# Delta-rule solve of a hybrid block: a later multiply by the decay, and other places for two taps, a convolution and the next group's q and k·beta on VectorE

### What does this kernel compute?

```python
qkv = silu(causal_depthwise_conv(qkv, conv_qkv))      # 4 taps
q, k = l2norm(q), l2norm(k)
k_beta = k * beta[..., None]
a_mat = where(strict, einsum("cd,sd->cs", k_beta, k) * decay, 0)
rhs = concat([v * beta, k_beta * exp(gc)])
sol = triangular_solve(a_mat, rhs, lower, unit_diagonal)   # u, w
qk = einsum("cd,sd->cs", q, k) * decay
q_dec, k_dec, g_last = q * exp(gc), k * exp(gc[-1] - gc), exp(gc[-1])
def step(state, ...):                                  # over the chunks
    v_new = u_c - w_c @ state
    o_c = qd_c @ state + qk_c @ v_new
    state = state * gl_c + kd_c.T @ v_new
# the other branch, whose 31 taps VectorE computes between the solve's steps
u = causal_depthwise_conv(glu_a * sigmoid(glu_b), dw_w) + dw_b   # 31 taps
```

### What does the change do?

On VectorE the multiply `at = ga * dt` moves from ahead of the three multiplies by columns (`kbe`, `kd`, `vb`) to behind them, `qk = gb * dt` moves from behind `xt` to directly behind `at`, and `taps(2)` moves from behind these to ahead of the three. In the last pair of a group, `cur_q` and the next `k_beta` move from behind the first state update to ahead of it, behind the taps of level 6; and of the convolution that follows the first update two taps are done there in place of one, with the other two behind the copy of the output in place of three. TensorE's own wait for `qk` at level 1 is taken out.

```diff
--- before.py
+++ after.py
@@ -685,8 +685,6 @@
                             norm_sum(G, p - 1, l - 1)
                         pe.wait_ge(y_evac, q * 6 + l)
                         pe.wait_ge(xt_evac, q * 6 + l)
-                        if l == 1:
-                            pe.wait_ge(self.qk_sem, 1 + q + 1)
                         for u in range(4):
                             if l < LEVELS - 1:
                                 last = mm(gb[:, u, 0:P // 2], xt[:, u, :], yy[:, u, :], start=True, stop=True)
@@ -1011,10 +1009,7 @@
                         k_beta(q, g, p)
                     dve.wait_ge(egc_done, 1 + q + 1)
                     tt(qd[:], cur[:, Q, :, 2 * p * P:2 * (p + 1) * P], egc[:], ALU.mult)
-                    dve.wait_ge(dt_done, q + 1)
-                    dve.wait_ge(qk_done, q + 1)
-                    dve.wait_ge(masked, 1 + q * 7)
-                    tt(at[:], ga[:], dt[:], ALU.mult).then_inc(at_ready, 1)
+                    taps(2)
 
                     dve.wait_ge(kvt_done, 1 + q + 1)
                     def col(x):
@@ -1025,10 +1020,13 @@
                     tt(v4(kbe), v4(gc), col(self.nbecol), ALU.mult)
                     tt(v4(kd), v4(gc), col(self.kdcol), ALU.mult)
                     tt(v4(vb), v4(gd), col(self.bcol), ALU.mult).then_inc(kv_read, 1)
+                    dve.wait_ge(dt_done, q + 1)
+                    dve.wait_ge(qk_done, q + 1)
+                    dve.wait_ge(masked, 1 + q * 7)
+                    tt(at[:], ga[:], dt[:], ALU.mult).then_inc(at_ready, 1)
+                    tt(qk[:], gb[:], dt[:], ALU.mult).then_inc(self.qk_sem, 1)
                     dve.wait_ge(masked, 1 + q * 7 + 1)
                     tt(xt[:], self.ident[:].unsqueeze(1).to_broadcast([P, 4, P]), atl[0][:], ALU.subtract).then_inc(x_upd, 1)
-                    tt(qk[:], gb[:], dt[:], ALU.mult).then_inc(self.qk_sem, 1)
-                    taps(2)
                     if p > 0:
                         lo(tile_no(G, p - 1, 2 if more else 3) + 2)
                     else:
@@ -1066,6 +1064,9 @@
                             conv(G, p, 0, range(2, TAPS_S))
                         if l == 5 and p < NPAIR - 1:
                             k_beta(q + 1, g, p + 1)
+                        if l == 6 and p == NPAIR - 1 and more:
+                            cur_q(G)
+                            k_beta(q + 1, G, 0)
                     for cc in range(2):
                         dve.wait_ge(o_done, 1 + q * 2 + cc + 1)
                         for hh in range(GH):
@@ -1074,16 +1075,14 @@
                                       op0=ALU.mult, op1=ALU.add)
                         ins.then_inc(s_upd, 1)
                         if cc == 0 and more and p == 3:
-                            cur_q(G)
-                            k_beta(q + 1, G, 0)
-                            conv(G, p, 1, range(0, 1))
+                            conv(G, p, 1, range(0, 2))
                         elif cc == 0:
                             taps(3)
                             dve.wait_ge(s_upd, 1 + q * 2 + 1)
                     dve.wait_ge(o_stored, 16 + q * 16)
                     v.tensor_copy(ob[:], gc[:].rearrange(FLAT)).then_inc(o_read, 1)
                     if more and p == 3:
-                        conv(G, p, 1, range(1, TAPS_S))
+                        conv(G, p, 1, range(2, TAPS_S))
                     if p == NPAIR - 1 and not more:
                         finish(q)
```

### What does the profiler show before the change?

One profiled execution on the slowest core, in us unless ns is written; L12 is line 12 of the kernel. 1 busy time (PEld: TensorE's weight loads), 2 busy tenths in 40 slices (PEclk: granted clock), 3 DMA queues, 4 the chain that ended last, 5 costly groups with the idle time before them and its releaser, 6 DMA issues. The chain is left out here.

```text
span 2706.0 us, 41858 instructions
## 1 busy us (share of the span) xinstructions
PE 2442.2 (90%) x12411; PEld 2019.2 (75%) x12412; DVE 1797.8 (66%) x2232; ACT 1299.3 (48%) x1566; POOL 754.5 (28%) x682
## 2 busy tenths in 40 slices
PE   7989999999999999977896978599999999999990
PEld 6868887888788788865685856488888887888770
DVE  3336888788778855645744658468666787667636
ACT  3253464355346533323422224367667776667641
POOL 2002222222232211104100213344444444444432
PEclk8989999999999999988998989799999999999995
DMA  4322223322222233317455323699999999999835
GB/s 105 79 43 67 63 48 59 83 58 53 56 71 57 55 90 89 87 49 240 130 165 217 121 80 127 226 295 324 299 287 294 320 329 341 281 288 296 293 79 202
DMA packets 244147, 436.01 MB, mean 161 GB/s; under 512 B 25096, under 2 KB 149000, under 8 KB 244046
## 3 DMA queue, kind: packets, MB, share of 16 engines
q1 hardware_dynamic: 211198, 350.70, 40.8%
q0 software_dynamic: 32848, 83.96, 11.9%
HBM read 370.88 MB, written 97.71 MB: 173 GB/s over the span
## 5 line engine op out<-in xcount | busy, mean ns | idle before, releaser
L59 PE MATMUL dn_pj<-x_hi,dn_hi 128*128 128x512 f32 x1024 | 431.9, 422 | 1.8 <-PEq L84 1.8
L61 PE MATMUL dn_pj<-x_hi,dn_lo 128*128 128x512 f32 x1024 | 405.6, 396 | 0.0
L1003 DVE SCALAR_TENSOR_TENSOR uc_half<-u_in,par,uc_half 128x512 f32<-128x512 f32 x480 | 395.6, 824 | 13.1
L60 PE MATMUL dn_pj<-x_lo,dn_hi 128*128 128x512 f32 x1024 | 403.5, 394 | 0.0
L59 PE MATMUL gu_ps<-e_hi,xg_hi 128*128 (+1 forms) x752 | 311.1, 414 | 0.0
L2421 DVE TENSOR_TENSOR e_lo<-e_raw,e_hi (+1 forms) x128 | 292.5, 2286 | 21.5 <-ACT e_hi L2360 21.3
L61 PE MATMUL gu_ps<-e_hi,xg_lo 128*128 (+1 forms) x752 | 295.2, 393 | 0.0
L60 PE MATMUL gu_ps<-e_lo,xg_hi 128*128 (+1 forms) x752 | 294.3, 391 | 0.0
L2360 ACT ACTIVATE e_hi<-e_raw (+1 forms) x128 | 245.1, 1917 | 44.6 <-PEq L84 34.2
L1141 POOL TENSOR_TENSOR a_lvl<-a_t,lvl_mask 128x512 f32<-128x512 f32 x112 | 156.3, 1412 | 291.6 <-PE dn_a L679 227.2
L61 PEld LDWEIGHTS dn_pj<-x_hi,dn_lo 128*128 128x128 f32 x1024 | 194.8, 190 | 44.8
(11 more groups left out here) (372 smaller groups left out, 5224.6 us busy)
## 6 DMA issues: line engine op xcount, KB each, us to landing
e_raw<-in_w_gate_e_dram SPq DMA_DIRECT2D x128, 512.0 KB, 5.4
e_raw<-in_w_up_e_dram SPq DMA_DIRECT2D x128, 512.0 KB, 7.7
e_raw<-in_w_down_e_dram SPq DMA_DIRECT2D x128, 512.0 KB, 8.0
dn_raw<-in_w_in_dram SPq DMA_DIRECT2D x64, 512.0 KB, 8.8
gate_rows<-qkv_next SPq DMA_DIRECT2D x16, 512.0 KB, 2.7
br_raw<-in_w_oa_dram SPq DMA_DIRECT2D x16, 512.0 KB, 4.4
br_gate<-gate_rows SPq DMA_DIRECT2D x32, 256.0 KB, 4.5
br_raw<-in_w_ob_dram SPq DMA_DIRECT2D x16, 512.0 KB, 4.1
```

Of the source, the lines that this page charges most:

```text
L59: nc.tensor.matmul(out, w_hi, x_hi, start=first, stop=False)
L60: nc.tensor.matmul(out, w_hi, x_lo, start=False, stop=False)
L61: return nc.tensor.matmul(out, w_lo, x_hi, start=False, stop=last)
L1003: ins = stt(out=uc[:], in0=u_in[:, t:t + HALF], scalar=w, in1=uc[:], op0=ALU.mult, op1=ALU.add)
```

### What were the times without the change?

| what | value |
|---|---|
| time, median of 3 runs | 2707.61 us (2707.3 to 2708.83) |
| profiled execution: its own time | 2707.61 us |
| its span | 2706.0 us |
| TensorE busy in the span | 2442.2 us (90%) |
| VectorE busy | 1797.8 us (66%) |
| ScalarE busy | 1299.3 us (48%) |
| GpSimd busy | 754.5 us (28%) |
| from 200 to 1190 us (the solves): TensorE busy | 958.04 of 990 us |
| the same stretch: VectorE busy | 755.46 of 990 us |
| TensorE waits for the state update, 12 times | 12.6 us |
| TensorE waits for ScalarE's V tile before the V transposes, 3 times | 8.9 us |

### What happened to the run time?

Slower: a run takes 2.8% more time than it did.

The changed kernel took 2782.09 us, the median of 4 runs (2779.45 to 2784.71), and the kernel before 2707.45 us beside it: a ratio of 1.0279, with a 95% interval of 1.0263 to 1.0294. It is 74.6 us slower, and the forecast range ended at 2768.

The account below looks back on a forecast made before the run. TensorE was taken as the bound, almost without a gap. Added waits of 25 us in nine solves, 10 in seven and 2 at group changes gave 37; slow clock added 6, making 43: 2750 us, range 2730 to 2768.

Parts of the forecast that it names:

- The mechanism: Before TensorE's first transpose of inv_t: taps and multiplies delay a_t, and GpSimd's mask, about 1.4 us, is no longer hidden.
- slow matmuls: Behind the new TensorE waits: granted clock 0.53, about 1.4 us lost each; half of nine waits, some 6 us.
- the nine solves without slack: At the first transpose of inv_t: TensorE waits 2.4 to 3.1 us more in each, about 25 us.
- the seven other solves: First solves of the four groups and the last group: 1 to 1.6 us slack, about 1.4 lost each, 10 us.
- The end of the groups: Three group changes: qkv_cur (1.22) and beta_bc (0.7) precede the first state update; convolution ends 0.7 us later; 2 us in all.
- The forecast's way to a faster kernel: Solves and group changes: taps fill idle VectorE, mask finds cover, 8.9 us of V waits vanish; 2699 us; chance of faster 0.06.

### Why was the prediction right in its direction and too small?

The forecast was 2750 us, in a range of 2730 to 2768; the changed kernel took 2782.09 us against 2707.45.

The mechanism held, and three terms of the sum were too small. Two slips carried most of the miss: slow matmuls were counted for only half of the nine solves without slack, the second to fourth of the first three groups (6 us forecast, 22 measured over the whole stage), and the seven other solves were taken to have slack that they lacked or lost (10 us forecast, 20 measured). The end of the groups was put at 2 us and took about 6 of TensorE's waits.

**The main cause.** The multiply that forms `at` was put behind the three column multiplies that used to hide GpSimd's first mask. The first inverse `xt` needs that mask, and TensorE transposes `xt` with nothing left to do ahead of it. So the mask stands open in the chain: the wait before these transposes rose from 0.3 us in one solve to 38.6 us over all 16, to which the taps ahead of `at` add. With this part alone (and `qk` directly behind `at`) the kernel took 2749.77 us against 2706.49 beside it (43.3 us more), and with this part alone undone 2741.39 against 2782.09 (40.7 us less). It is the largest part, over half of the 74.6 us. Undone, it gave back 21 us of TensorE's idle time and 18 us of busy time: in these nine solves TensorE still waited 1.25 to 1.64 us in place of 2.6, but the granted clock over the 4 us from the transposes on was 1.00 in place of 0.57 to 0.64.

**The mechanism and the wait were read rightly.** The forecast put TensorE's extra wait at 2.4 to 3.1 us in each of nine solves, from a chain of q_decayed, two taps, three multiplies, `at`, one mask and `xt`; it was 2.58 to 2.60 in each of these nine, and the chain from q_decayed to the end of `xt` grew from 4.46 to 7.44 us. `xt` itself took 1.73 us beside GpSimd's next mask, where it had taken 1.45; with `at` put back ahead of the taps, and GpSimd waiting for `xt` in place of masking, it took 0.68. The Trainium skill, "SBUF — State Buffer", in "SBUF: two separate sides", says that VectorE and GpSimd share one pair of ports that one instruction holds to its end, and that an operation of VectorE with two inputs in SBUF can stand behind one of GpSimd: the trace agrees, with 1.73 against 0.68 us for the same operation.

**The clock was the term most in error.** The forecast let half of the nine waits be followed by slow matmuls, for 6 us in all. Measured, the same matmuls of the stage kept TensorE busy some 22 us longer, 986.66 us in place of 964.42. The half had no row behind it: the granted clock over the next 4 us was 0.57 to 0.64 behind all nine waits, and 0.50 to 0.58 in four of the seven other solves. The price of one such stretch, 1.4 us, was near. One solve took 65.03 us at a mean clock of 0.97, where it had taken 61.20 at 1.00; of the 3.8 us, 1.6 are busy time (61.13 in place of 59.52) and 2.2 idle time. With one projection step of TensorE moved ahead of the transposes of the changed kernel, the wait fell to 1.64 us or less in the nine solves, the clock behind it was 1.00, and the time was 2760.53 us: 11.8 us less busy time and 9.2 us less idle time. The Trainium skill, "TensorE: Matmul & The Clock Gate", Part 1, says that the clock has two levels, 1.2 and 2.4 GHz, and follows how busy the engine was; the granted clock of 0.50 to 0.64 behind the waits, and of 1.00 behind the same transposes before the change, agree with that.

**The other seven solves lost twice what was forecast.** They were given 1 to 1.6 us of slack and a loss of 10 us in all. Their waits, before the transposes and for v_beta, came to some 20 us (38.6 less the nine times 2.59, plus 4.6 for v_beta). The first solves of the first three groups had hardly any slack: TensorE waited 3.03, 2.07 and 2.06 us there. In the last group the step left out was a transfer: the first tap overwrites the buffer that is being stored, and VectorE stood idle until the store had landed, 8.6 us in three solves. With `at` alone moved, the taps in their old place, TensorE waited only 0.74 us in each of these three. Before, the tap stood behind the multiplies and none of it was seen. With the taps alone moved, the kernel took 2738.02 us against 2706.49, 31.5 us more; TensorE waited 21.3 us for v_beta in that run, 6.7 of it in the last group, where VectorE stood idle for the store for 7.4 us.

**The end of the group was mis-sized.** The forecast had 2 us in all, with 0.7 us for the next k·beta; it takes 1.66 us there. It did so in the kernel before at all three group changes (1.66 to 1.67 us), and 0.7 is what it takes inside a group (0.68 to 0.69). The wait for the state grew by 1.22 + 1.66, that is 2.9 us, three times (12.6 to 21.3 us), and the wait for V gave back only 2.9 in all (8.9 to 6.0). With this part alone the kernel took 2718.04 us against 2706.49, 11.6 us more. The profile of that run shows 6.3 us of it in the stage. The profiled executions differ by 8.7 us (2716.27 and 2707.61) where the medians differ by 11.6; what makes up the 2.4 us outside the stage stays open.

**The forecast's way to a faster kernel did not come about.** It rested on the taps filling idle time and the V wait vanishing. The taps do fill the gap before the transposes of K and V land (0.24 us of idle VectorE in a solve with `at` alone moved), but they are serial with everything behind them, and of the 8.9 us two thirds stayed.

The parts do not add up: `at` alone, the taps alone and the end of the groups alone cost 43.3, 31.5 and 11.6 us, together 86, and the whole is 74.6. The first two lie in the same stretch of a solve: in most solves TensorE stood about 2.09 us with the one, up to 1.65 with the other, and 2.59 with both.

### What carries over to other kernels?

Before moving an instruction to a later place in an engine's list, ask which other engine starts on its result and what hid that engine's time; a producer that feeds a second engine belongs ahead of work that feeds nobody yet. Price a new wait of TensorE with the slow matmuls behind it, read from waits of that length in the trace, and give a reason for how many of the waits will be followed by them. Price a moved instruction by its own row at the place where it lands, with the transfers that it waits for. When filler work moves ahead of the chain, it carries its own waits with it.

### What did the runs show of the hardware?

The clock did not fall behind each wait of the same length. In the changed kernel the granted clock over the 4 us from the transposes on was 0.50 to 0.64 after all eleven waits of 2.58 to 2.60 us, 0.58 after one of 2.06, and 1.00 after one of 2.07 and one of 2.24. With `at` alone moved, it was 0.57 to 0.64 after five of ten waits of 2.06 to 2.10 us and 1.00 after the other five. With one projection step moved ahead of the transposes of the changed kernel, it was 1.00 after all eleven waits of up to 1.70 us, 0.50 and 0.57 after the two of 2.58, and 1.00 after one of 2.45.

The same subtraction on VectorE, two inputs of 128x512, took 0.68 us where GpSimd stood still and 1.73 us beside GpSimd's multiply of the same size.
